# A two-layer DeltaNet/conformer trunk: the in-chunk inverse is grown transposed, and silu moves to ScalarE

## The diff under test

The masks are turned, so that the lower matrix is kept instead of the upper one, and the first step of the 8x8 inverse runs from column 0 on. Its transposed inverse grows in the bank, so the turn `xtf` and one of the two copies around it go; the three `H` around it are spread, two of them between `rows` and the first level and one before `os0`. The product `rows` has 4 x 7 x 7 = 196 columns in place of 256. The lower decays (`dlow`, `decL`) go into `NT`, and the upper ones (`dmin`, `decT`) into `dec`, made apart and later. ScalarE's order is now `ksq, decL, kd, eg, near, decT`. Keys' gains are folded into the columns `sm[:, 7]` and `sm[:, 8]`, formed by VectorE at the head of `near_blocks`, behind a wait on GpSimd's `rk`. The silus of q, k, v and of the conformer branch are ScalarE's Silu, without VectorE's multiply; a one-element Exp stands ahead of each round's work.

```diff
-    near = (c < QUAD) & (c // SIDE == r % QUAD // SIDE) & (c % SIDE > r % SIDE)
+    near = (c < QUAD) & (c // SIDE == r % QUAD // SIDE) & (c % SIDE < r % SIDE)
     unit = (c >= QUAD) & (c < QUAD + SIDE) & (c - QUAD == r % SIDE)
-    mats = [r == c, r <= c, np.where(r <= c, 0.0, -1e4), near | unit]
+    mats = [r == c, r <= c, np.where(r <= c, 0.0, -1e4), np.where(c <= r, 0.0, 1e4), near | unit]
...
-PE_ORDER = "H H gr kt H kk kq H so H H H vt H H H rows H H H H H H fb H H H H H".split()
+PE_ORDER = "H H gr kt H kk kq H so H H H vt H H H rows H H H H H H fb H H H H H H H".split()
 for _l in range(BASE, LEVELS):
     PE_ORDER += ("H H H " if BASE < _l < LEVELS - 1 else "H H H H " if _l == LEVELS - 1 else "").split() + f"xt{_l} y{_l} H H H xy{_l}".split()
-PE_ORDER += "H H H xtf H H H vn0 H H os0".split()
+PE_ORDER += "H H H vn0 H H H os0".split()
...
-DVE_STEPS = ["hs", "kT", "qT", "dmin", "skE", "rden", "bnk2", "neg", "NT", "vT", "diag", "cin", "own"]
-DVE_STEPS += [f"z{SIDE - 1}"] + [f"z{_k}{_x}" for _k in range(SIDE - 2, 0, -1) for _x in "pa"] + ["X0", f"yd{BASE}", "attnT"]
+DVE_STEPS = ["hs", "dlow", "skE", "rden", "bnk2", "neg", "NT", "dmin", "gain", "diag", "cin", "own"]
+DVE_STEPS += ["z0"] + [f"z{_k}{_x}" for _k in range(1, SIDE - 1) for _x in "pa"] + ["X0", f"yd{BASE}", "attnT"]
 DVE_STEPS += [f"yd{_l}" for _l in range(BASE + 1, LEVELS)]
 DVE_STEPS += ["vn0", "s0"]
 for _c in range(1, NC):
     DVE_STEPS += [f"r{_c}", f"vn{_c}"] + ([f"s{_c}"] if _c < NC - 1 else [])
 DVE_TAIL = ["og", "vE", "oF", "olo"]
 
-ACT_STEPS = ["thk", "thq", "thv", "ksq", "eg", "decT", "kd", "near"]
+ACT_STEPS = ["kT", "qT", "vT", "ksq", "decL", "kd", "eg", "near", "decT"]
 ACT_STEPS += ["n2", "n3", "n4", "n5", "sgc"]
 for _l in range(BASE, LEVELS):
     ACT_STEPS += [f"XO{_l}", f"XE{_l}", f"XT{_l}"]
-ACT_STEPS += ["XF", "vs", "XTF", "qsq"]
+ACT_STEPS += ["vs", "XTF", "qsq"]
...
                     elif name == "kt":
-                        ve("kT")
+                        ac("kT")
                         turn(bank[1], kT, name)
                     elif name == "kk":
                         each(bank[2], kT, kT, name)
                     elif name == "kq":
-                        ve("qT")
+                        ac("qT")
                         each(bank[3], kT, qT, name)
                     elif name == "vt":
-                        ve("vT")
+                        ac("vT")
                         pe.wait_ge(ve_tl.sem, ve_tl.after(rn - 1, "og"))
                         turn(bank[4], va, name)
                     elif name == "rows":
                         ve("own")
-                        mm(bank[2][:, 0:SIDE * wide], cst[:, I_LV, :], own.rearrange("p r f -> p (r f)")).then_inc(*pe_dn.step(name))
+                        mm(bank[2][:, 0:NC * side_1 * side_1], cst[:, I_LV, :], own.rearrange("p r c i -> p (r c i)")).then_inc(*pe_dn.step(name))
...
-                    elif name == "xtf":
-                        ve("attnT")
-                        ac("XF")
-                        turn(bank[3], X, name)
...
-                    even = alternate(bank[0], lv, 0)
+                    odd = alternate(bank[0], lv, 1)
-                        m = mm(even[:, q * nb:q * nb + nb, :], XT[:, q * P:q * P + P], YD[:, q * P:q * P + P].rearrange("p (b s) -> p b s", s=2 << lv),
+                        m = mm(odd[:, q * nb:q * nb + nb, :], XT[:, q * P:q * P + P], YD[:, q * P:q * P + P].rearrange("p (b s) -> p b s", s=2 << lv),
...
-                    silu_halves(rd)
                     negative(c0 + 7)
                     dense_steps(4, *dense)
                     hi(Rd, c0 + 8)
                     ab_exps()
                     negative(c0 + 8)
+                    silu_halves(rd)
                     front(rd)
                     dense_steps(5, *dense)
 
                 def silu_halves(rd):
 
-                    act.wait_ge(pe_dn.sem, pe_dn.after(rd - 1, "xtf"))
+                    act.wait_ge(pe_dn.sem, pe_dn.after(rd - 1, f"p{NC - 1}"))
                     act.wait_ge(ve_ds.sem, ve_ds.after(rd, "k3"))
-                    nc.scalar.activation(Y[:, :], ka[:, :], ACT.Tanh).then_inc(*ac_dn.step("thk"))
-                    nc.scalar.activation(X[:, :], qa[:, :], ACT.Tanh).then_inc(*ac_dn.step("thq"))
+                    nc.scalar.activation(kT[:, :], ka[:, :], ACT.Silu, scale=2.0).then_inc(*ac_dn.step("kT"))
+                    act.wait_ge(ac_dn.sem, ac_dn.after(rd - 1, "qsq"))
+                    nc.scalar.activation(qT[:, :], qa[:, :], ACT.Silu, scale=2.0).then_inc(*ac_dn.step("qT"))
 
                 def front(rn):
 
                     act.wait_ge(ve_ds.sem, ve_ds.after(rn, "v3"))
-                    nc.scalar.activation(thv[:, :], va[:, :], ACT.Tanh).then_inc(*ac_dn.step("thv"))
+                    nc.scalar.activation(va[:, :], va[:, :], ACT.Silu, scale=2.0).then_inc(*ac_dn.step("vT"))
...
-                        nc.scalar.activation(packed(X, 0, lv), alternate(bank[0], lv, 1), ACT.Copy).then_inc(*ac_dn.step(f"XO{lv}"))
-                        nc.scalar.activation(packed(X, 1, lv), alternate(bank[0], lv, 0), ACT.Copy).then_inc(*ac_dn.step(f"XE{lv}"))
+                        nc.scalar.activation(packed(X, 0, lv), alternate(bank[0], lv, 0), ACT.Copy).then_inc(*ac_dn.step(f"XO{lv}"))
+                        nc.scalar.activation(packed(X, 1, lv), alternate(bank[0], lv, 1), ACT.Copy).then_inc(*ac_dn.step(f"XE{lv}"))
...
+                    nc.scalar.activation(first[:, :], pw[:, 0, 0:1], ACT.Exp)
                     pe_("kt")
                     for c in range(NC):
                         a = nc.scalar.activation(vs[:, c * P:c * P + P], bank[1][:, c * P:c * P + P], ACT.Square, accum_out=ksum[:, c:c + 1])
                     a.then_inc(*ac_dn.step("ksq"))
-                    ve("dmin")
-                    nc.scalar.activation(qd[:, :], bank[0][:, :], ACT.Exp).then_inc(*ac_dn.step("eg"))
-                    nc.scalar.activation(dec[:, :], dec[:, :], ACT.Exp).then_inc(*ac_dn.step("decT"))
+                    ve("dlow")
+                    nc.scalar.activation(NT[:, :], NT[:, :], ACT.Exp, scale=-1.0).then_inc(*ac_dn.step("decL"))
                     for c in range(NC):
                         a = nc.scalar.activation(kd[:, c * P:c * P + P], bank[1][:, c * P:c * P + P], ACT.Copy, scale=hs[:, HS_KD, c:c + 1])
                     a.then_inc(*ac_dn.step("kd"))
+                    nc.scalar.activation(qd[:, :], bank[0][:, :], ACT.Exp).then_inc(*ac_dn.step("eg"))
                     ve("NT")
                     for q in range(P // QUAD):
                         w = slice(q * QUAD, q * QUAD + QUAD)
                         a = nc.scalar.activation(near[w], chunked(NT)[w, :, w], ACT.Copy)
                     a.then_inc(*ac_dn.step("near"))
-                    odd_columns(2)
-                    odd_columns(3)
+                    ve("dmin")
+                    nc.scalar.activation(dec[:, :], dec[:, :], ACT.Exp).then_inc(*ac_dn.step("decT"))
+                    even_columns(2)
+                    even_columns(3)
                     hi(*held)
-                    ve("vT")
-                    odd_columns(4)
-                    odd_columns(5)
+                    even_columns(4)
+                    even_columns(5)
...
-                    pe_(f"xy{LEVELS - 1}")
-                    nc.scalar.activation(X[:, :], bank[0][:, :], ACT.Copy).then_inc(*ac_dn.step("XF"))
                     act.wait_ge(po_dn.sem, po_dn.after(rn, "rk"))
+                    ve("gain")
                     pe_("vt")
                     act.wait_ge(ac_dn.sem, ac_dn.after(rn, "ksq"))
                     for c in range(NC):
-                        a = nc.scalar.activation(vs[:, c * P:c * P + P], bank[4][:, c * P:c * P + P], ACT.Copy, scale=sm[:, 3, c:c + 1])
+                        a = nc.scalar.activation(vs[:, c * P:c * P + P], bank[4][:, c * P:c * P + P], ACT.Copy, scale=sm[:, 7, c:c + 1])
                     a.then_inc(*ac_dn.step("vs"))
-                    pe_("xtf")
-                    nc.scalar.activation(XT[:, :], bank[3][:, :], ACT.Copy).then_inc(*ac_dn.step("XTF"))
+                    pe_(f"xy{LEVELS - 1}")
+                    nc.scalar.activation(XT[:, :], bank[0][:, :], ACT.Copy).then_inc(*ac_dn.step("XTF"))
...
-                    nc.scalar.activation(NT[:, :], qT[:, :], ACT.Square, scale=float(np.sqrt(P * EPS))).then_inc(*ac_dn.step("qsq"))
+                    nc.scalar.activation(dec[:, :], qT[:, :], ACT.Square, scale=float(np.sqrt(P * EPS))).then_inc(*ac_dn.step("qsq"))
...
+                    nc.scalar.activation(cth[k % 2][:, :], hb[k % 4][:, :], ACT.Silu, scale=2.0).then_inc(cth_done, 1)
+
+                c_silu(0)
                 for k in range(KT):
                     if k < KT - 1:
-                        c_tanh(k + 1)
-                    act.wait_ge(cp_done, l * 8 + (k + 1))
-                    nc.scalar.activation(c_hi[:, k, :], hb[k % 4][:, :], ACT.Copy).then_inc(chi_done, 1)
```

(110 more changed lines are left out.)

## What the kernel has to compute

```python
qkv = jax.nn.silu(causal_depthwise_conv(qkv, qkv_conv_w))
...
q = l2norm(q.reshape(shp)) * (HEAD_DIM_DN ** -0.5)
k = l2norm(k.reshape(shp))
...
decay_strict = jnp.exp(jnp.where(strict, diff, -jnp.inf))
decay_incl = jnp.exp(jnp.where(incl, diff, -jnp.inf))
kb = k * beta[..., None]
m = jnp.einsum('bhnid,bhnjd->bhnij', kb, k) * decay_strict
rhs = jnp.concatenate([v * beta[..., None], kb * jnp.exp(gc)[..., None]], axis=-1)
sol = lax.linalg.triangular_solve(eye + m, rhs, left_side=True, lower=True)
u, w = sol[..., :dv], sol[..., dv:]
attn = jnp.einsum('bhnid,bhnjd->bhnij', q, k) * decay_incl
...
    v_new = u_c - jnp.einsum('bhck,bhkv->bhcv', w_c, state)
    o = jnp.einsum('bhck,bhkv->bhcv', qd_c, state) + jnp.einsum('bhij,bhjv->bhiv', a_c, v_new)
    state = state * eg[..., None, None] + jnp.einsum('bhck,bhcv->bhkv', kd_c, v_new)
```

## Where the time went without the edit

| | before |
|---|---|
| median time | 2680.63 us |
| profiled execution: time, span | 2680.78 us, 2679.0 us |
| busy share of the span: TensorE, VectorE, ScalarE, GpSimd | 99%, 59%, 41%, 10% |
| granted clock of TensorE | 0.999 |
| chain that ended last: TensorE, VectorE | 95%, 3% |
| one round, from 553.16 to 600.47 us: its length | 47.31 us |
| busy in it: TensorE, VectorE, ScalarE, GpSimd | 47.21, 43.34, 33.86, 11.28 us |
| TensorE idle before the turns of line 713, until ScalarE's X (line 1110) | 7.4 us in 14 places |
| in that round, `near_blocks` from the first mask multiply (558.50) to the end of its last (559.26 + 0.43) | 1.19 us |
| table loads on ScalarE, whole program | 6, 1.283 us each |

### Its profile

One profiled execution on the slowest core, in us unless ns is written; L12 is line 12 of the kernel. 1 busy time (PEld: TensorE's weight loads), 2 busy tenths in 40 slices (PEclk: granted clock), 3 DMA queues, 4 the chain that ended last, 5 costly groups with the idle time before them and its releaser, 6 DMA issues.

```text
span 2679.0 us, 35216 instructions
## 1 busy us (share of the span) xinstructions
PE 2665.4 (99%) x12744; PEld 2216.4 (83%) x12744; DVE 1590.5 (59%) x2685; ACT 1100.6 (41%) x1817; POOL 265.8 (10%) x243
## 2 busy tenths in 40 slices
PE   9999999999999999999999999999999999999998
PEld 7888878888888888888888888788888888888887
DVE  6554358999985345553355543689999834455532
ACT  4222247777753232222222222477777523322222
POOL 0000022122220010000000000222212100100000
PEclk9999999999999999999999999999999999999999
DMA  4233336565553223333323233455656432223331
GB/s 169 94 95 102 99 91 149 130 154 132 135 136 102 94 94 96 101 95 95 103 95 94 94 94 102 104 142 125 149 128 161 99 118 94 95 94 99 93 96 66
DMA packets 85209, 295.02 MB, mean 110 GB/s; under 512 B 10224, under 2 KB 10992, under 8 KB 85104
## 3 DMA queue, kind: packets, MB, share of 16 engines
q1 hardware_dynamic: 68112, 235.72, 27.7%
q0 software_dynamic: 16704, 57.68, 11.5%
q10 hardware_dynamic: 288, 0.27, 0.0%
HBM read 233.86 MB, written 2.10 MB: 88 GB/s over the span
## 4 chain that ended last, share of the span: by engine, by line
PE 95%; DVE 3%; issue 1%; ACT 0%; DMA 0%; DVEq 0%; SPq 0%; POOLq 0%; POOL 0%
PE bank L466 94%; DVE cacc L1569 1%; PE bank L665 1%; PE bank L713 1%; DVE X L1673 1%; DVE X L1676 0%; DVE bank L1679 0%; ACT X L1110 0%; DMA xT<-in_x 0%; DVE X L1668 0%; PE bank L486 0%; DVE h_lo L1296 0%; DVE csum L1590 0%; DVE c_all L1572 0%; DVE y L1371 0%
## 5 line engine op out<-in xcount | busy, mean ns | idle before, releaser
L1271 DVE TENSOR_TENSOR w_lo<-raw,w_hi 128x1024 fp32r<-128x1024 f32 x342 | 422.7, 1237 | 535.6 <-ACT w_hi L879 535.5
L879 ACT ACTIVATE w_hi<-raw 128x1024 fp32r<-128x1024 f32 x446 | 469.5, 1054 | 651.2 <-PE bank L466 651.2
L466 PE MATMUL bank<-h_hi,w_hi 128*128 128x512 f32 x1504 | 587.4, 391 | 1.0 <-issue 0.5
L466 PE MATMUL bank<-h_hi,w_lo 128*128 128x512 f32 x1504 | 585.6, 389 | 0.0
L466 PE MATMUL bank<-h_lo,w_hi 128*128 128x512 f32 x1504 | 585.3, 389 | 0.0
L466 PE MATMUL bank<-g_hi,w_lo 128*128 128x512 f32 x928 | 380.7, 410 | 0.0
L466 PE MATMUL bank<-g_hi,w_hi 128*128 128x512 f32 x928 | 378.1, 407 | 0.0
L466 PE MATMUL bank<-g_lo,w_hi 128*128 128x512 f32 x928 | 369.2, 398 | 0.0
L1569 DVE SCALAR_TENSOR_TENSOR cacc<-c_raw,ncol,cacc 128x512 f32<-128x512 f32 x464 | 334.5, 744 | 2.6 <-ACT cacc L1128 2.2
L466 PEld LDWEIGHTS bank<-h_hi,w_hi 128*128 128x128 f32 x1504 | 282.3, 188 | 62.6 <-issue 2.2
L466 PEld LDWEIGHTS bank<-h_hi,w_lo 128*128 128x128 f32 x1504 | 282.3, 188 | 59.1
(11 more groups left out here) (260 smaller groups left out, 3267.3 us busy)
## 6 DMA issues: line engine op xcount, KB each, us to landing
raw<-in_w_in SPq DMA_DIRECT2D x128, 512.0 KB, 3.7
w_lo<-raw POOLq DMA_DIRECT2D x104, 512.0 KB, 5.3
raw<-in_ffn_w_up SPq DMA_DIRECT2D x88, 512.0 KB, 3.4
raw<-in_ffn_w_gate SPq DMA_DIRECT2D x87, 512.0 KB, 3.5
raw<-in_ffn_w_down SPq DMA_DIRECT2D x64, 512.0 KB, 3.5
raw<-in_ffn_w_down SPq DMA_DIRECT2D x32, 384.0 KB, 3.1
raw<-in_w_a_out SPq DMA_DIRECT2D x16, 512.0 KB, 3.5
raw<-in_w_b_out SPq DMA_DIRECT2D x16, 512.0 KB, 3.6
```

What stands on the lines that cost most here:

```text
L466: return nc.tensor.matmul(o, a, b, start=start, stop=stop, **kw)
L879: nc.scalar.activation(w_hi[c % SLOTS][:, :], raw[c % SLOTS][:, :], ACT.Copy).then_inc(hi_done, 1)
L1271: tt(w_lo[c % SLOTS][:, :], raw[c % SLOTS][:, :], w_hi[c % SLOTS][:, :].bitcast(F32), ALU.subtract).then_inc(lo_v, 1)
```

## Forecast, written ahead of the run

The prediction took TensorE to bound the kernel, busy 47.21 of 47.31 us in a round. Its sum was 2680.6 - 13.6 (shorter stream) + 26.6 (stands before rows) = 2693.6, about 2694 us; range 2671 to 2703 us.

## Timing with the edit

The kernel now needs 1.2% more time.

The changed kernel takes 2712.7 us (median of 4 runs, 2712.53 to 2714.05) against 2680.59 us (4 runs): slower by 32.1 us, a ratio of 1.012 (95% interval 1.0108 to 1.0132). The forecast was slower, 2694 us, 13.4 us more than before; the rise was more than twice that.

What follows compares the result with a forecast made beforehand.

Steps and rivals of the forecast that it cites:

- VectorE's wait for `rk`: Ahead of the near blocks VectorE newly waits for GpSimd's rk, whose end moves from 559.86 to 560.55 us.
- The stand in a steady round: TensorE stands about 1.9 us before rows, in the 14 rounds that have a predecessor: 26.6 us.
- The two gain operations: VectorE's two tiny operations between rk and the near blocks, about 0.35 us by their neighbours.
- What the shorter stream gives: TensorE's shortened stream and a closed wait save 0.85 us a round, 13.6 us in 16 rounds.
- The left-out turn: Removing the turn before vn0 from TensorE's stream saves 0.45 us a round.
- the narrower product: The product rows shrinks from 256 to 196 columns, saving an estimated 0.1 us a round.
- the short wait at the first level's turn: TensorE's wait there closes, as two more twelfths stand ahead of it; counted as 0.3 us a round.
- The first round of each layer: It lacks the mean's root ahead of rk, so no stand was counted there, only the 0.85 us saved.
- the table loads: Silu's table and back, 1.283 us each, should mostly fit into ScalarE's idle time of some 13 us a round.
- The strongest case for the other side: rk comes early, TensorE never stands at rows, time about 2667 us; faster by over 0.2% had chance 0.24.

Runs made afterwards that it cites:

- both edits together: The changed kernel with the wait on rk and the gain operations moved behind X0, and Tanh in place of the mixer's Silu: 2678.42 us, ratio 0.9992 to before.

## Review

### Why the prediction had the direction right and the size wrong

**Main cause.** Before, only ScalarE waited for GpSimd's `rk` (the root that gives the keys' gain), late in the round. The change makes VectorE wait for it as well, at the head of the near blocks, which are on the way to the small product `rows` that TensorE takes in a fixed order. TensorE stood 25.2 us there in 16 rounds, where it had not stood before. With nothing but that wait and its two operations moved behind the write of X0, the start of the inverse, the time fell from 2712.7 to 2684.26 us, 28.4 of the 32.1 us that the change cost. The mechanism that the prediction named, VectorE's wait for `rk`, was the right one.

**The stand in a steady round: predicted 1.9 us, measured 1.51 us.** The sum put `rk` 0.7 us later and 1.54 us of VectorE's work behind it. In the trace GpSimd's multiply starts 4.58 us behind the round's first small product, in place of 3.59, so about 1 us later, but another root that GpSimd takes ahead of `rk` took 1.03 us in place of its former 1.5, and `rk` ended only 0.56 us later; VectorE needed 1.24 us. The two gain operations took 0.16 us, counted as 0.35. The term was 0.4 us too large, and that it came so near is in part luck: GpSimd started later than counted and that other root was shorter.

**What the shorter stream gives: predicted 0.85 us a round, measured 0.02 us** (a stand of 1.51 us less a rise of 1.49). This was the first step that failed. The left-out turn, the narrower product and the short wait at the first level's turn (it did close) were counted in full, on the ground that TensorE is the bound. But the same edit took two twelfths of the dense projection and the turn from between the last level and the first use of VN (a chunk's new values), and VectorE's seven fillings there (convolution steps that use up its spare time, 4.64 us) did not shrink. Before, VectorE was done with them and waited for TensorE ahead of VN, by its timeline:

```profile
579.97 1.40 DVE L1569 SCALAR_TENSOR_TENSOR cacc<-c_raw,ncol,cacc 128x512 f32<-128x512 f32 x2
...
584.91 0.35 DVE L1751 TENSOR_SCALAR VN<-bank,sm 128x128 f32<-128x128 f32 x1 [0.22 <-PE bank L466]
```

Now TensorE waits 0.53 us for VN in each of 16 rounds, 8.4 us in all. With the wait on `rk` and the table switches both out of the way, a round still took 47.16 us, 0.15 below the 47.31 of before. With one convolution tap of 0.66 us taken out of those fillings it took 46.54 us, 0.77 below, with TensorE never idle: the gain was there, and this wait held it. Counted in full, it made the sum 0.83 us too low in each of 14 rounds, 11.6 us, against which the stand's 0.4 us too much gave 5.5 back; the sum was 19 us too low in all.

**The first round of each layer: predicted 0.85 us faster, measured 5.8 us slower.** This was the second failed step, and the larger one: 6.65 us in each of the two rounds, 13.3 us. The sum reasoned that the other root does not stand ahead of `rk` in that round, so that TensorE does not stand, and that the table loads mostly fit into ScalarE's idle time, some 13 us a round. Not in this round. Here the change also moves the silus of keys and queries behind other work of ScalarE: k's Tanh started at 403.26 us before, its Silu starts at 412.68 now. ScalarE's idle stretch of 4.27 us lies ahead of both loads, and both fell straight on the path. ScalarE's timeline after the change:

```profile
408.52 0.60 ACT L1036 ACTIVATE hf<-bank 128x512 f32<-128x512 f32 x1 [4.27 <-DVE bank L1449]
...
411.39 1.28 ACT L1077 ACT_TABLE_LOAD   x1
412.68 0.63 ACT L1077 ACTIVATE kT<-ka 128x512 f32<-128x512 f32 x1
...
414.85 1.28 ACT L1128 ACT_TABLE_LOAD   x1
416.15 0.20 ACT L1128 ACTIVATE first<-pw 128x1 f32<-128x1 f32 x1
416.25 0.26 ACT L1131 ACTIVATE vs<-bank 128x128 f32<-128x128 f32 x1
```

The keys' squares start at 416.25 us. Before, and with Tanh in Silu's place, which switches no tables there, they start at:

```profile
413.36 0.28 ACT L1132 ACTIVATE vs<-bank 128x128 f32<-128x128 f32 x1 [0.79 <-PE bank L665]
413.52 0.27 ACT L1131 ACTIVATE vs<-bank 128x128 f32<-128x128 f32 x1
```

TensorE waits 0.69 us for kT and then 3.17 us for `own`, so that `rows` comes 3.85 us later in the round than before, and its clock falls behind that stand, another 1.6 us. The kernel with Tanh took 2700.03 us, 12.7 less than the changed kernel, and 8.6 of those came from the two first rounds. The loads were thus the second cause. The wait on `rk` has a part in these rounds too: with it moved, the stand of 3.17 us was 1.9. No run left these two silus at their old place, so what their move alone costs is not shown.

A switch costs little more than its load: kT's silu starts 2.36 us behind the start of the operation ahead of it (410.32 to 412.68), and 0.95 us without the load (410.44 to 411.39, with Tanh), so 1.41 us. The Trainium skill, "ScalarE: Activation LUTs", section "What ACT_TABLE_LOAD costs", gives about 1283 ns for the load, which this trace shows to the nanosecond in its mean, and about 1380 ns of drain besides, 2.66 us in all. The drain does not appear as time between operations here: the measurement decides, and two switches a round are 2.8 us of ScalarE.

**The sum as measured.** 14 steady rounds at +1.49 us are 20.9 us; two first rounds at +5.8 us make the rest (11.6 us, of which the remainder of the program gives back 0.5). The prediction had 14 times 1.05 and twice -0.85, 13 us. The strongest case for the other side, that `rk` is early enough for TensorE never to stand, did not occur.

**Open.** Between its first and last microseconds the clock fell twice in the profile of the changed kernel, once with the wait on `rk` moved, twice with one tap less besides, and never in the two kernels with Tanh in Silu's place. What decides whether it falls behind a stand is not shown, nor how often it fell in the executions that were only timed. The ten runs of each of those two middle kernels lie in two groups, 1.3 and 1.6 us apart; the ten runs with both edits together, and no fall in the profile, lie within 0.65 us.

### What to carry to other kernels

In a kernel whose bound engine takes small steps in a fixed order among its large ones, count a shortened stream only after asking, for each small step, whether its operand still comes in time: taking out a step also takes away the time that another engine used behind it. A wait for a slow helper engine should stand just ahead of the first operation that needs the value (here X0 was early enough), not at the head of a chain that the bound engine waits for. Look at the first round by itself: idle time of a round says nothing of what fits into it, if it does not lie where the new work comes.

### What the runs showed of the hardware

TensorE's granted clock fell to the 1.2 GHz level within 1 us of its return from a stand of 3.17 us, and stayed there 3.4 us, in the first round of both layers. The 14 steady rounds with a stand of 1.35 us held 2.4 GHz throughout. With the wait on `rk` moved, and with one tap less besides, the stand was 1.9 us in both first rounds, and in each kernel the clock fell in one of the two; in the latter it also fell once, 2 us behind a stand of 1.3 us at the convolution's sum, and did not in the other layer. So the length of a stand alone does not tell whether the clock falls. A stand costs its own length and, in some cases, 1.6 us more: with the wait moved, the first round with a fall took 50.55 us and the one without 48.97.

A table load of 1.283 us between two operations of ScalarE moved the second one back by 1.41 us.
